# Decoder layer on one core: y's squares and their sums by chunk, and another order of the attention tiles

**Profiler page.** One profiled execution on the slowest core, in us unless ns is written; L12 is line 12 of the kernel. 1 busy time (PEld: TensorE's weight loads), 2 busy tenths in 40 slices (PEclk: granted clock), 3 DMA queues, 4 the chain that ended last, 5 costly groups with the idle time before them and its releaser, 6 DMA issues.

```text
span 1072.3 us, 15382 instructions
## 1 busy us (share of the span) xinstructions
PE 999.5 (93%) x4634; PEld 750.7 (70%) x4635; DVE 831.9 (78%) x1375; ACT 684.7 (64%) x1007; POOL 158.7 (15%) x163
## 2 busy tenths in 40 slices
PE   5999777899988999999999999999999999988896
PEld 4887455787446777777777777777777777666475
DVE  6636859573779788888888888888888888766896
ACT  5323867412146777777777777777777777766546
POOL 1001210100011121221221221221221122111000
PEclk9999989699999999999999999999999999999999
DMA  7422010514137999999999999999989999997871
GB/s 204 156 79 79 32 48 20 203 40 184 45 127 289 359 358 368 388 354 364 368 349 376 366 348 360 356 354 349 366 336 348 369 356 381 377 373 285 344 305 78
DMA packets 69522, 290.61 MB, mean 271 GB/s; under 512 B 22384, under 2 KB 22896, under 8 KB 43376
## 3 DMA queue, kind: packets, MB, share of 16 engines
q1 hardware_dynamic: 50192, 255.54, 62.0%
q0 software_dynamic: 19008, 33.60, 8.3%
q10 hardware_dynamic: 288, 1.05, 0.3%
HBM read 286.97 MB, written 38.80 MB: 304 GB/s over the span
## 4 chain that ended last, share of the span: by engine, by line
PE 33%; DMA 33%; DVE 19%; ACT 7%; issue 5%; SPq 2%; DVEq 0%; POOL 0%; ACTq 0%; POOLq 0%
DMA WD<-in_w_dram 29%; DVE ul L1432 6%; PE PS L1820 4%; PE PS L1821 3%; PE PS L1822 3%; ACT uh L915 3%; PE PS L2091 3%; PE PS L2068 3%; PE PS L2070 3%; PE PS L2069 3%; DMA TL<-routed 2%; SPq L612 2%; PE PS L2055 1%; DVE mx L1242 1%; ACT LS L948 1%
## 5 line engine op out<-in xcount | busy, mean ns | idle before, releaser
L1432 DVE TENSOR_TENSOR ul<-RU,uh 128x2048 fp32r<-128x2048 f32 x132 | 301.9, 2288 | 68.1 <-ACT uh L915 68.1
L915 ACT ACTIVATE uh<-RU 128x2048 fp32r<-128x2048 f32 x132 | 253.1, 1919 | 9.2 <-issue 8.9
L2068 PE MATMUL PS<-ul,xgh 128*128 128x512 f32 x528 | 212.3, 402 | 0.0
L2070 PE MATMUL PS<-uh,xgl 128*128 128x512 f32 x528 | 206.6, 391 | 0.0
L2069 PE MATMUL PS<-uh,xgh 128*128 128x512 f32 x528 | 205.3, 389 | 0.0
L964 ACT ACTIVATE WK<-PS,wgt 128x512 f32<-128x512 f32 x132 | 90.8, 688 | 105.5 <-PE PS L2097 105.5
L1748 POOL DMA_INDIRECT routed<-WK,ixd x66 | 68.3, 1035 | 513.7 <-ACT WK L964 341.6
L2091 PE MATMUL PS<-WD,WK 128*128 128x512 f32 x264 | 135.7, 595 | 3.3 <-issue 2.1
L2070 PEld LDWEIGHTS PS<-uh,xgl 128*128 128x128 f32 x528 | 99.1, 188 | 22.1
L2069 PEld LDWEIGHTS PS<-uh,xgh 128*128 128x128 f32 x528 | 99.5, 188 | 19.1
L2068 PEld LDWEIGHTS PS<-ul,xgh 128*128 128x128 f32 x528 | 99.9, 189 | 18.2
(11 more groups left out here) (292 smaller groups left out, 1628.1 us busy)
## 6 DMA issues: line engine op xcount, KB each, us to landing
RU<-in_w_dram SPq DMA_DIRECT2D x132, 1024.0 KB, 8.4
WD<-in_w_dram SPq DMA_DIRECT2D x66, 1024.0 KB, 13.1
TL<-routed SPq DMA_DIRECT2D x16, 1024.0 KB, 12.9
wraw<-in_w_in_dram SPq DMA_DIRECT2D x20, 512.0 KB, 5.5
wraw<-in_w_out_dram SPq DMA_DIRECT2D x8, 512.0 KB, 3.2
TL<-in_w_ple_gate_dram SPq DMA_DIRECT2D x2, 2048.0 KB, 12.2
h<-in_x_dram SPq DMA_DIRECT2D x4, 512.0 KB, 7.4
swu<-in_ws_dram SPq DMA_DIRECT2D x2, 1024.0 KB, 5.9
```

The costliest lines, as they stand in the source:

```text
L915: act.activation(up_half(uh[w][:, :], g), up_half(RU[:, w, :], g), ACT.Copy).then_inc(up_hi, 1)
L1432: v.tensor_tensor(up_half(ul[w][:, :], g), up_half(RU[:, w, :], g), up_half(uh[w][:, :], g), ALU.subtract).then_inc(up_lo, 1)
L2068: pe.matmul(up_bank(s % 2), xh, up_cols(ul[w][:, :], c), start=(c == 0), stop=False)
L2070: mm = pe.matmul(up_bank(s % 2), xl, up_cols(uh[w][:, :], c), start=False, stop=(c == KC - 1))
```

**Starting point.**

| what | value |
|---|---|
| time, median of 3 runs | 1076.37 us (1073.48 to 1076.68) |
| the profiled execution's own time / its span | 1073.88 us / 1072.3 us |
| the nine rounds and what follows, to the first matmul of `rec_half` | about 94 to 203.8 us |
| PE / DVE / ACT busy, share of the span | 93% / 78% / 64% |
| VectorE's maximum over 2x384 / 2x512 scores (L1242) | 0.96 / 1.23 us |
| VectorE's combination of the two halves over 384 columns (L1255, L1256) | 0.42 and 0.62 us |
| the same over 512 columns | 0.49 and 0.75 us |
| VectorE's maximum over 2x384, 2x512: rounds 3 and 4 / rounds 5 and 6 | from 132.47 and 152.41 / 164.25 and 174.25 us |

**Computes.**

```
hn = rms_norm(h, ln_mix)
z = hn @ w_in                      # columns: rec_x 512 | rec_gate 512 | q 512 | k 512 | v 512
# group A, the recurrence, channel blocks of 64
xc = causal_conv_width_4(rec_x)
r, i = sigmoid(xc @ w_a + b_a), sigmoid(xc @ w_i + b_i)
a = exp(-8 r softplus(-lambda)); u = sqrt(1 - a*a) * i * xc
y = scan(a, u) * gelu(rec_gate);   y_rec = rms_norm(y, g_rec)
# group B, differential attention: 4 heads, two 64-wide halves each, causal blocks of 128 queries
o = (softmax(q1 k1^T) - lam * softmax(q2 k2^T)) @ v;   y_att = rms_norm(o, g_sub) * 0.8
h = h + concat(y_rec, y_att) @ w_out
# then: a mixture of 64 experts with top-8 routing, a shared expert, a gated embedding, a norm
```

**Modification.** The order of attention's tiles begins with the longest row tile (i = 3) in round 0. By rounds, i was 1, 0, 1, 2, 2, 3, 3, 0 and is 3, 1, 0, 1, 2, 3, 2, 0. y's squares move from GpSimd to ScalarE. Their sums over the channels are made for each chunk by itself, into columns of another bank, and VectorE adds the four partial sums. ScalarE copies the transposed weights of attention ahead of the exponentials in rounds 5 to 7. VectorE subtracts quarter 3 of chunk 4 in round 3 right behind quarter 2, ahead of the combinations. At the end it makes the gained low parts of y (`gained`) between the last splits.

```diff
-        ATT_STEPS = [... for i, half in ((1, 0), (0, 0), (1, 1), (2, 0), (2, 1), (3, 0), (3, 1), (0, 1)) for j in range(2)]
+        ATT_STEPS = [... for i, half in ((3, 0), (1, 0), (0, 0), (1, 1), (2, 0), (3, 1), (2, 1), (0, 1)) for j in range(2)]
+        SS_BANK = ring_at[("Z", 2 * RC - 2)] % 2
+        REC_BANK = (1, 2, 3, 0)
...
# SyncE
-            eng.wait_ge(rec_ss, 1)
+            eng.wait_ge(rec_ss, RC)
...
# ScalarE
+            def y_square(c):
+                eng.wait_ge(rec_y, c + 1)
+                act.activation(ysq[:, c, :], yT[:, c, :], ACT.Square).then_inc(rec_sq, 1)
+            def y_hi(c):
+                eng.wait_ge(rec_y, c + 1)
+                eng.wait_ge(z_full, len(ring))
+                act.activation(ah[:, c, :], yT[:, c, :], ACT.Copy, scale=cols[:, GR, c:c + 1]).then_inc(yh_done, 1)
...
+                if RC < k <= 2 * RC:
+                    evac_wT(2 * k - 2)
+                    evac_wT(2 * k - 1)
                 if k < 8:
                     exps(2 * k)
                     exps(2 * k + 1)
...
-                if 1 <= k <= 2 * RC:
+                if 1 <= k <= RC:
                     evac_wT(2 * k - 2)
                     evac_wT(2 * k - 1)
...
                 if k == 2 * RC - 2:
                     split_hi(5, 0)
+                    y_square(0)
                 if k == 2 * RC - 1:
                     split_hi(5, 1)
                     gate_tanh(RC - 1)
+                    y_square(1)
...
+                if k == 2 * RC:
+                    for c in range(RC - 1):
+                        y_hi(c)
+                    y_square(RC - 2)
+                    y_hi(RC - 1)
+                    y_square(RC - 1)
...
# VectorE
                 if k == RC - 1:
-                    split_lo(4, (2,))
+                    split_lo(4, (2, 3))
                 if k < 8:
                     combine(2 * k)
                     combine(2 * k + 1)
-                if k == 2 * RC:
-                    for c in range(RC):
-                        gained(c)
...
-                if k == RC - 1:
-                    split_lo(4, (3,))
...
                 if k == 2 * RC - 1:
                     split_lo(5, (1,))
                     gated(RC - 1)
-                    split_lo(5, (2, 3))
-
-            eng.wait_ge(rec_ss, 1)
-            v.tensor_scalar(rec_rstd[:, :], PS[:, 4, 0:NT], 1.0 / DR, EPS, ALU.mult, ALU.add).then_inc(mixn_v, 1)
+                if k == 2 * RC:
+                    for c in range(RC - 1):
+                        gained(c)
+                    split_lo(5, (2,))
+                    gained(RC - 1)
+                    split_lo(5, (3,))
+            eng.wait_ge(rec_ss, RC)
+            ch.link(v.tensor_reduce(rec_rstd[:, :], PS[:, SS_BANK, 0:RC * NT].rearrange("p (c t) -> p t c", t=NT), AX_X, ALU.add))
+            v.tensor_scalar(rec_rstd[:, :], rec_rstd[:, :], 1.0 / DR, EPS, ALU.mult, ALU.add).then_inc(mixn_v, 1)
...
# GpSimd
-            for c in range(RC):
-                eng.wait_ge(rec_y, c + 1)
-                g.tensor_tensor(ysq[:, c, :], yT[:, c, :], yT[:, c, :], ALU.mult).then_inc(rec_sq, 1)
...
# TensorE
+            def y_square_sums(c):
+                eng.wait_ge(z_free, ring_at[("Z", 2 * RC - 2)] + 1)
+                eng.wait_ge(rec_sq, c + 1)
+                for t in range(NT):
+                    mm = pe.matmul(PS[:, SS_BANK, c * NT + t:c * NT + t + 1], ysq[:, c, t * P:(t + 1) * P], ones[:, 0:1],
+                                   start=True, stop=True)
+                mm.then_inc(rec_ss, 1)
...
+                if k >= 2 * RC - 1:
+                    y_square_sums(k - 2 * RC + 1)
...
-            eng.wait_ge(rec_sq, RC)
-            for t in range(NT):
-                for c in range(RC):
-                    mm = pe.matmul(PS[:, 4, t:t + 1], ysq[:, c, t * P:(t + 1) * P], ones[:, 0:1],
-                                   start=(c == 0), stop=(c == RC - 1))
-            mm.then_inc(rec_ss, 1)
+            y_square_sums(RC - 2)
+            y_square_sums(RC - 1)
...
             eng.wait_ge(y_ready, RC)
             rec_half(0)
```

More of the change, by code:

```diff
@@ L444, in build_layer @@
         NS = 4 * H
-        ATT_STEPS = [(i, 2 * half + j) for i, half in ((1, 0), (0, 0), (1, 1), (2, 0), (2, 1), (3, 0), (3, 1), (0, 1)) for j in range(2)]
+        ATT_STEPS = [(i, 2 * half + j) for i, half in ((3, 0), (1, 0), (0, 0), (1, 1), (2, 0), (3, 1), (2, 1), (0, 1)) for j in range(2)]
         HALVES = 2
@@ L840, in _ @@
                     gate_tanh(k - 1 - RC)
-                if k == 2 * RC:
-                    for c in range(RC):
-                        eng.wait_ge(rec_y, c + 1)
-                        eng.wait_ge(z_full, len(ring))
-                        act.activation(ah[:, c, :], yT[:, c, :], ACT.Copy, scale=cols[:, GR, c:c + 1]).then_inc(yh_done, 1)
                 if 1 <= k <= RC:
@@ L1331, in rec_residual @@
                 hh = h[:, t, n * BANK:(n + 1) * BANK]
-                v.scalar_tensor_tensor(out=hh, in0=PS[:, u % 4, :], scalar=rec_rstd[:, t:t + 1], in1=hh,
+                v.scalar_tensor_tensor(out=hh, in0=PS[:, REC_BANK[u % 4], :], scalar=rec_rstd[:, t:t + 1], in1=hh,
                                        op0=ALU.mult, op1=ALU.add).then_inc(rec_added, 1)
@@ L1918, in rec_half @@
             def rec_half(u):
-                if u >= 4:
+                if u == 3:
+                    eng.wait_ge(mixn_v, 1)
+                elif u >= 4:
                     eng.wait_ge(rec_added, u - 3)
-                mix_half(rec_full, u % 4, u, 5)
+                mix_half(rec_full, REC_BANK[u % 4], u, 5)
             eng.wait_ge(z_free, len(ring))
             eng.wait_ge(att_exp, 2 * NS)
-            eng.wait_ge(rec_sq, RC)
-            for t in range(NT):
-                for c in range(RC):
-                    mm = pe.matmul(PS[:, 4, t:t + 1], ysq[:, c, t * P:(t + 1) * P], ones[:, 0:1],
-                                   start=(c == 0), stop=(c == RC - 1))
-            mm.then_inc(rec_ss, 1)
+            y_square_sums(RC - 2)
+            y_square_sums(RC - 1)
+            eng.wait_ge(z_free, len(ring))
+            eng.wait_ge(att_exp, 2 * NS)
             eng.wait_ge(y_ready, RC)
@@ L1947, in _ @@
                 if u < 4:
-                    eng.wait_ge(rec_added, 4 + u + 1)
+                    eng.wait_ge(rec_added, 4 + REC_BANK.index(u) + 1)
                 mix_half(mix_full, u, u, 6)
```

**Effect.** New time over old: 0.9967, so close to no change.

| | kernel before | changed kernel |
|---|---|---|
| median of 21 runs | 1077.28 us (1073.48 to 1082.19) | 1074.94 us (1070.05 to 1080.16) |
| ratio to before, 95% interval | | 0.9967 (0.9953 to 0.9982) |
| span of the profiled execution | 1072.3 us | 1075.5 us |

What follows compares the result with a forecast made beforehand. Where the change acts, VectorE's list and TensorE's waits for it were taken to set the time. Gains of 6.5 and 5.2 us less 2.5 us for the clock gave 9.2 us, so 1067.0 us, range 1061.5 to 1073.0 us.

Steps and rivals of the forecast that it cites:

- everything won before the expert loop was to shift the rest: Mixer ahead of the expert loop: every microsecond won there should move all that follows earlier by as much.
- the sum: Whole forecast gain: 6.5 us from the early subtraction plus 5.2 us at the end less 2.5 us, 9.2 us.
- the early subtraction: Round 3, quarter 3 of chunk 4: round 4's scores come near 145.5 us instead of 151.9 us, 6.5 us won.
- The order of the tiles: Attention's rounds: rounds 0 and 1 grow by 2.8 us, rounds 2, 3 and 6 shrink by as much, near zero.
- The end behind y: Ahead of the recurrence's first half: only 1.74 us of sums follow the last square; 198.6 against 203.8 us, 5.2 us won.
- the clock: Recurrence's halves at the end: they would run in TensorE's half-speed time, which the slow sums covered before; costs some 2.5 us.

**Why the prediction was wrong.**

The forecast was 1067.0 us in a range of 1061.5 to 1073.0 us; measured were 1074.94 us, a ratio of 0.9967 to the kernel before. The direction was right, the size was not.

**The step that failed: everything won before the expert loop was to shift the rest.** The forecast followed the gain to the first half of the recurrence's output projection and took the way from there for unchanged. At the recurrence's first residual, where VectorE adds this half to h, the changed kernel was 9.03 us ahead, and the sum had said 9.2 us. But the change also turned the order of the PSUM banks of the recurrence's halves from 0, 1, 2, 3 to 1, 2, 3, 0, because the partial sums of y's squares lie in bank 0. Attention's halves still began with bank 0, now the last to come free. TensorE stood idle for 3.17 us until the last residual was done, where it had idled 0.43 us, and behind it the first matmuls ran at half speed. At the first addition of attention's halves the lead was down to 4.88 us, and that is the main cause of the small gain. It is shown from both sides. The changed kernel with attention's halves in the order in which the banks come free took 1070.69 us (ratio 0.991, 0.9874 to 0.9946), and its lead there was 9.28 us. The kernel before with nothing but the turned banks took 1084.20 us (ratio 1.0054, 1.003 to 1.0079). The new wait could have been priced before the run: the change turns `rec_added` 5 into `rec_added` 8 ahead of attention's first half, and in the kernel before the last residual ended at 232.99 us, while TensorE began this half at 229.75 us.

**The measured gain comes above all from the early subtraction.** This is quarter 3 of the rec_gate weights, subtracted in round 3 ahead of the combinations; the forecast gave it 6.5 us. Alone, put into the kernel before, it brought round 4's first maximum forward by 6.99 us, the recurrence's first residual by 6.39 us and the time to 1072.86 us (ratio 0.9942, 0.9912 to 0.9971). VectorE's idle time of 8.01 us ahead of round 4's scores fell to 0.99 us. This step held.

**The order of the tiles** was forecast to cost nothing. With the old order put back into the changed kernel the first residual came 0.67 us sooner. Against that kernel rounds 0 and 1 grow by 1.91 and 0.93 us and rounds 3 and 6 shrink by 1.18 and 0.92 us, about as forecast. Round 2 was to shrink by 0.9 us as well and does not (13.81 against 13.82 us): VectorE has 0.39 us less to do in it, but waits 0.38 us longer for ScalarE (0.17 and 1.86 us with the new order, 1.65 us with the old one).

**The end behind y was mis-sized**: 5.2 us won less 2.5 us for the clock were forecast, 2.7 us in all. From the last product with y to the first residual it took 14.76 us before and 14.53 us after: 0.23 us. Up to the recurrence's first matmul 0.74 us were won (9.83 us before, 9.09 us after), not 5.2 us. The forecast followed VectorE's list from y's completion; but ScalarE's list came last. It had two splits of weights (1.99 us), attention's output and weight copies to do before its copies of y, which began at 189.11 us, 2.3 us after y was complete. VectorE idled 3.00 us for them (timeline of VectorE after):

```profile
186.16 0.69 DVE L1281 SCALAR_TENSOR_TENSOR WK<-MX,WK 128x512 f32<-128x512 f32 x1
189.85 2.08 DVE L1287 SCALAR_TENSOR_TENSOR al<-WK,cols,ah 128x512 fp32r<-128x512 f32 x3 [3.00 <-ACT ah L796]
```

The squares of the last two chunks then stood behind copies, and two chunks of sums (3.54 us), not one (1.74 us), followed. The clock cost 0.5 us, not 2.5 us: the recurrence's first half ran at half speed to its end (200.58 us), and before it had done so too but for its last matmuls (from 208.16 us on); it took 5.33 us instead of 4.83 us.

**What made up for it was not in the sum at all.** In the kernel before, y's squares on GpSimd held VectorE up in three rounds, 0.86 us in each: VectorE's multiplication of one column took 1.02 us at 168.90 and 178.90 us, beside GpSimd's squares at 168.87 and 178.87 us. Put back on GpSimd in the changed kernel, the squares delayed the last product with y by 2.55 us, but the first residual by only 0.66 us (one run): the end behind y then took 12.64 us instead of 14.53 us, without the squares in ScalarE's list. So the move of the squares freed VectorE in the rounds and loaded ScalarE at the end, and the forecast saw neither. Its sum of 9.2 us met the measured 9.03 us by luck: one term was 2.5 us too large and another, nearly as large, was missing.

The Trainium skill, GPSIMD Engine Reference, section 1 (Specifications), says that GpSimd's SBUF interfaces are shared with VectorE, with contention for VectorE's instructions that have two SBUF inputs. By that, the one-column product, with both inputs in SBUF, is such an instruction, and this case's trace agrees: 1.02 us beside the square, 0.16 us without.

**The clock.** Behind the wait of 3.17 us the granted clock was 0.67 of 2.4 GHz over 4.4 us, where part of the matmuls ran at 1.2 GHz (one every 0.43 us instead of every 0.23 us); with the wait removed these matmuls ran at full speed. So the wait costs more than its length: 2.74 us more of idle time came to 4.15 us in this trace. The clock does not come back at the same point each time. In three other kernels with the same wait of 3.17 us (the kernel before with the turned banks, the changed kernel with the old order of tiles, and with the squares on GpSimd) it stayed at half speed longer, and from the first residual to the first addition these took 29.86 to 29.94 us, the changed kernel 28.80 us, the kernel before 24.65 us. So the wait cost 5.2 to 5.3 us there, and at that price would leave the changed kernel a lead of some 3.8 us (an estimate), close to the 3.5 us measured.

The Trainium skill, TensorE: Matmul & The Clock Gate, section "What's actually happening", puts it so that "the default state is throttled, and activity releases the throttle". By that, TensorE can be slow behind idle time, and the trace agrees: 0.67 behind the wait of 3.17 us, full speed behind one of 0.43 us.

**What stays open.** In the profiled executions the rest of the kernel, from the first addition of attention's halves to the end, took between 838.9 us (before) and 853.0 us (the changed kernel with attention's banks put right, the fastest of all by its median). Most of this is the spread of single executions: that of 853.0 us belongs to an execution of 1078.96 us, the longest of seven with a median of 1070.69 us. If the mixer takes the same in every execution of a kernel, the rest takes 842.3 to 844.7 us at the medians of the six kernels that were timed repeatedly (an estimate: the rest in the profile, plus the median, less the profiled execution's own time). The cause of the differences that are left was not tested. In the kernel before VectorE waits 1.54 us for the shared expert's down projection, in the traces of all the other kernels 3.21 to 3.34 us, the slower one with the turned banks among them; in the changed kernel's trace part of this projection ran at half speed (6.26 us for eight matmuls on the chain against 3.67 us). The ratios of the five kernels timed repeatedly against the kernel before agree with their distances in the mixer within their intervals. ScalarE's earlier copies of the weights, and the sums by chunk without the other changes, were not timed by themselves.

**What to carry to other kernels.**

When a change turns a ring of PSUM banks, follow the ring into the next stage: its first writer must meet the bank that is free first, or it waits for the last reader. Carry a gain through to the next point where all engines meet, and read each engine's list there, the one that was idle before too. Price a wait of TensorE above its length, by rows at either clock, and look for instructions of VectorE that grow while GpSimd works.

**What the runs showed of the hardware.**

- A VectorE product of 128x1 elements took 1.02 us beside a GpSimd product of 128x512 f32 (1.04 us) and ended with it; alone it took 0.16 us. Beside another product of GpSimd (1.35 us) it took 1.07 us and ended with it too, while a reciprocal that ran in the same time took 0.15 us.
- The square of 128x512 f32 took 1.04 us on GpSimd (1.97 us on the chain for the last chunk of the kernel before, where VectorE was subtracting) and 0.61 us on ScalarE.
- A sum over one 128x512 chunk by four one-column matmuls took 1.77 us at the lower clock (3.54 us for two chunks, 6.96 us for four): the cost goes with the number of chunks.
